# A 384-token hybrid trunk step: small column groups as one 96-column operand, the router in four column groups, attention scores over 128 rows

**Trace summary.** The page is one execution under the profiler, slowest core; times in us unless marked ns, Lnnn a source line. Parts: engine busy times, 40 slices in busy tenths (PEclk is TensorE's granted clock), DMA queues, the critical chain, the costliest instruction groups (busy, mean ns, idle before and its releaser), DMA issues. The chain is left out here.

```text
span 2746.3 us, 39870 instructions
## 1 busy us (share of the span) xinstructions
PE 2482.5 (90%) x16940; PEld 1530.3 (56%) x16940; DVE 902.2 (33%) x1540; ACT 517.9 (19%) x964; POOL 95.5 (3%) x64
## 2 busy tenths in 40 slices
PE   6999999889989988999479999998898999799993
PEld 3546654554577555555345466546545775555552
DVE  2246412431558222111212553124406582311102
ACT  2133302310133021101020332022102230210100
POOL 0000000100022000000000000001000210000000
PEclk8999999999979989999789999998999899799996
DMA  7221053103411251999452211321143012539992
GB/s 244 99 103 62 1 184 107 47 31 126 154 42 47 92 220 69 407 419 414 163 195 87 93 61 62 138 92 46 62 150 126 20 57 83 215 137 411 417 388 100
DMA packets 144997, 409.94 MB, mean 149 GB/s; under 512 B 9447, under 2 KB 37095, under 8 KB 136105
## 3 DMA queue, kind: packets, MB, share of 16 engines
q1 hardware_dynamic: 128744, 388.37, 37.4%
q10 hardware_dynamic: 14336, 12.59, 1.4%
q0 software_dynamic: 1728, 6.29, 0.7%
HBM read 388.59 MB, written 18.64 MB: 148 GB/s over the span
## 5 line engine op out<-in xcount | busy, mean ns | idle before, releaser
L296 PE MATMUL ps<-hT,ring 128*128 128x384 f32 x1344 | 460.8, 503 | 25.7 <-ACT hT L417 12.1
L296 PEld LDWEIGHTS ps<-hT,ring 128*128 128x128 f32 x1344 | 262.1, 197 | 211.2 <-issue 38.8
L296 PE MATMUL ps<-ring,hT 128*128 128x512 f32 x768 | 336.8, 599 | 3.9 <-PEq L1197 3.9
L296 PE MATMUL ps<-arena,ring 128*128 128x384 f32 x768 | 251.3, 489 | 12.1 <-DVE arena L479 8.1
L296 PEld LDWEIGHTS ps<-ring,hT 128*128 128x128 f32 x768 | 147.2, 192 | 192.6 <-issue 191.5
L296 PEld LDWEIGHTS ps<-arena,ring 128*128 128x128 f32 x768 | 146.0, 191 | 115.5 <-issue 16.6
L1666 PE MATMUL ps<-ring,arena 128*32 128x256 f32 x3072 | 169.1, 380 | 4.6 <-DVE arena L1878 4.6
L328 PE MATMUL ps<-cst,arena 128*128 128x128 f32 x492 | 88.2, 336 | 92.6 <-DVE arena L1918 33.5
L1666 PE MATMUL ps<-arena 128*32 128x256 f32 x3072 | 169.1, 380 | 0.0
L328 PEld LDWEIGHTS ps<-cst,arena 128*128 128x128 f32 x492 | 71.4, 174 | 122.2 <-DVE arena L1918 36.0
L1666 PEld LDWEIGHTS ps<-ring,arena 128*32 128x32 f32 x3072 | 97.9, 110 | 71.7 <-DVE arena L1878 5.8
(11 more groups left out here) (267 smaller groups left out, 2641.2 us busy)
## 6 DMA issues: line engine op xcount, KB each, us to landing
ring<-in_e_w SPq DMA_DIRECT2D x48, 2048.0 KB, 14.4
arena<-in_e_w SPq DMA_DIRECT2D x48, 2048.0 KB, 15.4
ring<-in_w_in SPq DMA_DIRECT2D x36, 2048.0 KB, 8.5
ring<-in_w_ada SPq DMA_DIRECT2D x24, 2048.0 KB, 7.9
ys_rows<-arena ACTq DMA_DIRECT2D x128, 96.0 KB, 9.7
ring<-in_a_wo SPq DMA_DIRECT2D x4, 2048.0 KB, 11.6
ring<-in_b_wo SPq DMA_DIRECT2D x4, 2048.0 KB, 8.4
ring<-in_c_wo SPq DMA_DIRECT2D x4, 2048.0 KB, 8.5
```

Of the source, the lines that this page charges most:

```text
L296: ins = pe.matmul(out, a, b, start=(i == 0), stop=(i == len(pairs) - 1))
```

**Timings so far.**

- time, median of 3: 2749.82 us (2743.71 to 2752.22)
- the profiled execution: 2748.14 us, its span 2746.3 us
- TensorE matmul busy: 2482.5 us, 90% of the span
- TensorE weight load busy (overlaps matmul): 1530.3 us, 56%
- VectorE / ScalarE / GpSimd busy: 902.2 / 517.9 / 95.5 us
- mean granted TensorE clock: 0.936 of full speed
- DMA: 409.94 MB, mean 149 GB/s

**Computes.**

```python
h = rmsnorm(x) * (1 + scale1) + shift1
u = split_proj(h, w_in)          # among its columns: shared rotary key (32),
                                 # SSD step (2 x 16), GLA gate rank (2 x 16)
q, k = ...                       # 16 heads of 64 + 32 = 96 features
o_a  = attend(q, k, v)           # softmax(q k^T) v, context tokens read context only
x   += gate1 * (mixture of the three branches) @ w_out

h = rmsnorm(x) * (1 + scale2) + shift2
scores = sigmoid(h @ router_w)   # 16 experts; top group, then top 2 in it
x += gate2 * moe(h, scores)      # each expert: silu(h w1) * (h w3), then w2
```

**Change tried.** There are four parts. The rotary key and step columns (64), formerly three token-major groups of eight matmuls, join the gate columns (32) in one feature-major group of eight matmuls with 96 columns; VectorE copies 64 of its rows to memory and three transposes bring them to tokens. The router's eight products run feature-major in four column groups of 32, are copied by ScalarE, and one matmul for each token tile against `fold` adds the four groups and turns them. The attention scores contract over 128 rows, of which the last 32 are zeros written by GpSimd. The router weights are padded to 32 columns, and their load now stands behind the first three weight loads.

```diff
-        rw = sb("rw", [P, KD, NE])
+        rw = sb("rw", [P, KD, 32])
@@ first block, SyncE
-                sp.dma_start(rw[:, :, :], router_w.rearrange("(k p) e -> p k e", p=P)).then_inc(sem["xin"], 16)
                 load_weights(sp, 0, 0, RING)
+                sp.wait_ge(*following(sp, "cond_clear"))
+                sp.dma_start(rw[:, :, 0:NE], router_w.rearrange("(k p) e -> p k e", p=P)).then_inc(sem["xin"], 16)
                 sp.wait_ge(sem["xin"], 64)
@@ first block, VectorE
+                dve.memset(rw[:, :, :], 0.0)
@@ projections, TensorE
-                    out = claim(pe, "krdt")
-                    for t in range(NT):
-                        ins = matmuls(pe, out[:, 64 * t:64 * t + 64],
-                                      [(hT[:, k, tok(t)], wsm[:, k, 0:64]) for k in range(KD)])
-                    ins.then_inc(*makes("krdt"))
-                    out = claim(pe, "low")
-                    matmuls(pe, out[0:2 * RANK, 0:T], [(wsm[:, k, 64:96], hT[:, k, :]) for k in range(KD)]
+                    matmuls(pe, claim(pe, "low")[0:96, 0:T], [(wsm[:, k, :], hT[:, k, :]) for k in range(KD)]
                             ).then_inc(*makes("low"))
                     ...
                     square_sum(pe, "nckv", sq2, KVL // P, [("ckv", j) for j in range(KVL // P)])
+                    pe.wait_ge(*read("low"))
+                    out = claim(pe, "krdt")
+                    for t in range(NT):
+                        ins = pe.transpose(out[:, 64 * t:64 * t + 64], small_f[0:64, tok(t)], ident[0:64, 0:64])
+                    ins.then_inc(*makes("krdt"))
                     token_major(pe, W_BQ, "bq")
@@ projections, VectorE: the two copies out of krdt move behind cqn_ready
+                    dve.tensor_copy(lowT[0:2 * RANK, :], bank("low")[64:96, 0:T]).then_inc(*counts("dve_step"))
                     dve.wait_ge(*counted("dve_step"))
+                    dve.tensor_copy(small_f[0:64, :], bank("low")[0:64, 0:T]).then_inc(*reads("low"))
@@ attention, TensorE
-                        pe.matmul(out[:, 0:P * (k1 - k0)], head_qT[0:QK, h % 2, tok(t)],
-                                  head_kT[0:QK, h % 2, P * k0:P * k1], start=True, stop=True).then_inc(*makes(("s", i)))
+                        pe.matmul(out[:, 0:P * (k1 - k0)], head_qT[:, h % 2, tok(t)],
+                                  head_kT[:, h % 2, P * k0:P * k1], start=True, stop=True).then_inc(*makes(("s", i)))
                     ...
+                    pe.wait_ge(*following(pe, "pad_clear"))
@@ attention, GpSimd
+                    pool.memset(head_qT[QK:P], 0.0)
+                    pool.memset(head_kT[QK:P], 0.0).then_inc(*counts("pad_clear"))
@@ experts, TensorE
+                    out = claim(pe, "parts")
+                    for i in range(2):
+                        for g in range(4):
+                            ins = pe.matmul(out[32 * g:32 * g + 32, 0:T], rw[:, 2 * g + i, :], hT[:, 2 * g + i, :],
+                                            start=(i == 0), stop=(i == 1))
+                    ins.then_inc(*makes("parts"))
+                    for q in range(2):
+                        transposed(pe, ("ht", 0, q), [hT[:, 4 * q + i, tok(0)] for i in range(4)])
+                    pe.wait_ge(*read("parts"))
                     out = claim(pe, "route")
                     for t in range(NT):
-                        ins = matmuls(pe, out[:, NE * t:NE * t + NE], [(hT[:, k, tok(t)], rw[:, k, :]) for k in range(KD)])
+                        ins = pe.matmul(out[:, NE * t:NE * t + NE], rstd[:, tok(t)], fold[:, 0:NE], start=True, stop=True)
                     ins.then_inc(*makes("route"))
-                    for t in range(NT):
+                    for t in range(1, NT):
@@ experts, ScalarE
+                    act.wait_ge(*made("parts"))
+                    act.activation(rstd[:, :], bank("parts")[:, 0:T], ACT.Copy).then_inc(*reads("parts"))
+                    act.wait_ge(*read("parts"))
```

More of the change, by code:

```diff
@@ L125, in trunk_kernel @@
             "yoff_ready", "y_ready", "merged_ready", "chosen_ready", "iota_in", "sums_ready", "cleared", "starts_ready", "picked", "tokens_in", "hidden_ready", "moe_ready", "stored",
-            "sil_ready", "slots_ready", "rows_ready",
+            "sil_ready", "slots_ready", "rows_ready", "pad_clear",
             "act_step", "dve_step", "pool_step")
@@ L556, in trunk_kernel @@
         sq_heads = carve(24320, H_A, QK)
+        small_f = carve(25856, T)
         rope_tmp = carve(20992, 4, H_A, ROPE // 2)
@@ L732, in _ @@
                     norm_dve(dve, 0)
-                    dve.wait_ge(*made("krdt"))
-                    s = bank("krdt")[:, 0:NT * 64].rearrange("p (t c) -> p t c", c=64)
-                    dve.tensor_copy(dtraw[:, :, :], s[:, :, 32:64]).then_inc(*counts("dve_step"))
+                    dve.wait_ge(*made("low"))
+                    dve.tensor_copy(lowT[0:2 * RANK, :], bank("low")[64:96, 0:T]).then_inc(*counts("dve_step"))
                     dve.wait_ge(*counted("dve_step"))
[L737 to L740, removed]
+                    dve.tensor_copy(small_f[0:64, :], bank("low")[0:64, 0:T]).then_inc(*reads("low"))
                     dve.wait_ge(*read("low"))
@@ L750, in _ @@
                     dve.wait_ge(*counted("cqn_ready"))
+                    dve.wait_ge(*made("krdt"))
+                    s = bank("krdt")[:, 0:NT * 64].rearrange("p (t c) -> p t c", c=64)
+                    dve.tensor_copy(dtraw[:, :, :], s[:, :, 32:64]).then_inc(*counts("dve_step"))
+                    dve.wait_ge(*counted("dve_step"))
+                    dve.tensor_copy(kr[:, 0:NT, :], s[:, :, 0:32]).then_inc(*reads("krdt"))
+                    dve.wait_ge(*read("krdt"))
                     root_mean(dve, "nckv", KVL)
@@ L875, in _ @@
                             weigh_values(i - 1)
+                @block.gpsimd
+                def _(pool):
+                    pool.memset(head_qT[QK:P], 0.0)
+                    pool.memset(head_kT[QK:P], 0.0).then_inc(*counts("pad_clear"))
                 @block.scalar
```

**After the run.** Run time stayed within half a per cent, down by 0.19%.

| | before | after |
|---|---|---|
| time, median of 15 runs each | 2748.9 us (2742.52 to 2752.22) | 2743.27 us (2735.89 to 2745.57) |
| ratio after / before | | 0.9981, 95% interval 0.9974 to 0.9989 |
| span of the profiled execution | 2746.3 us | 2742.6 us |
| TensorE matmul busy | 2482.5 us | 2454.6 us |
| mean granted TensorE clock | 0.936 | 0.940 |

The kernel became 5.6 us faster, 0.2%: a real difference, but within the 0.3% to which the forecast gave a chance of 0.41; it held a larger gain to be likelier (0.50). TensorE's busy time fell by 28 us, five times as much as the time.

The account below looks back on a forecast made before the run. TensorE was taken to bound the kernel where three parts of the change act, loads at the start. Small group -10, router -9, scores -2.5 and start +13 sum to -8.5 us, giving 2741 us, range 2730 to 2753.

Parts of the forecast that it names:

- The small group: Small group in each layer: 96 columns cost what 32 did, three transposes add 0.4 us; 5 us a layer saved, 10 in all.
- The router: Router matmuls up to the experts' start: 10.42 us become 5.9 with four column groups; 4.5 us a layer saved, 9 in all.
- The scores: Attention scores over 128 rows: whether 96 rows cause the gap behind each score was open; half counted, 2.5 us saved.
- The ceiling of 5 us: Attention scores: the most that 96 scores could give back, with successors starting after 0.70 us where 0.65 is needed.
- The start: Kernel start: router weights behind 6.3 MB land near 25 us instead of 9.5; 16 us, 2.75 comes back, 13 lost.
- The strongest way to the other side: Start costs all 16 us; stages behind small groups and router turn gains into waits for weights, giving 2762 us.
- The sum: Whole kernel: -10 - 9 - 2.5 + 13 = -8.5 us, close to the bound of 0.3%.

**Why the prediction was right in its direction and range, and where its terms missed.**

**The main cause.** The change saves time on TensorE's path in two places and gives most of it back at the start. By the two traces, the 96-column small group saves 5.2 us a layer and the four-group router 3.8 us a layer, 17.9 us in all; the router weights, whose load was put behind 6.3 MB of weight loads, arrive at 25.7 instead of 9.5 us, and the first projection starts 14.4 us later. 14.4 - 17.9 is -3.5 us, and the spans differ by -3.7 us; by the medians it is -5.6. With the router load alone put back ahead of the weight loads the kernel took 2728.34 us: 14.9 us under the changed kernel (2743.27), 19.8 us under the one before (2748.11, measured beside it). This shows the loss at the start by a run, and that the two gains together reach the end. Their shares are less sure: with the router's matmuls put back as well, so that only the 96-column group and the 128-row scores are left of the change, the kernel took 2740.41 us, 7.7 us under the one before instead of the 10.3 of the small-group stretches; in its trace the sorting matmuls and first expert products behind the router took 46.3 us a layer, 43.5 before the change, at a lower granted clock.

**The small group: right.** The forecast was 5 us a layer, on the ground that a float32 group of 384 columns takes the same time with 96 weight columns as with 32. It took 5.32 us with 96 and 5.35 with 32, and the three transposes 0.33 us from start to next start. VectorE's copies were done at 102.4 us, while TensorE ran the square sums up to 105.2 us.

**The router: mechanism right, size 1.5 us too large.** Forecast were 9 us for both layers, measured 7.5. The step that failed is the path behind the matmuls, where the forecast had nothing but the eight transposes and six short matmuls. The parts and first transposes came as priced, and the six short matmuls even faster (0.6 us instead of 1.3, at a granted clock of 1.00 where the price came from a stretch at 0.5), but ScalarE's sigmoid table load, 1.28 us, which used to run while TensorE worked on the router, now started only when the router's last matmul was done. With the copy of the parts moved from ScalarE to VectorE the load went back to right behind the scaling of `hT` at 1020.00 us, and the stretch from router to sorting shrank from 24.35 to 22.93 us. So ScalarE's copy ahead of the sigmoid exposed the table load; why the load does not stand ahead of the copy is open. The clock has a part of the same order: in the run with the router load early the stretch took 23.8 us instead of 24.35, as its first eight transposes ran at a granted clock of 0.80 instead of 0.53. Against the token-major router at that early start (28.3 us) the saving was then 4.5 us a layer, the size forecast, with the table load still exposed.

**The scores: wrong, 2.5 us forecast, nothing measured.** The step that failed was to give the row count half the blame for the 0.05 us gap behind each score. With 128 rows the successor of a 384-column score starts 0.70 us after it (256.36 to 257.06), with 96 rows put back 0.70 us as well (261.36 to 262.06), and the whole kernel then took 2744.43 us, within noise of 2743.27. The ceiling of 5 us was also too high: only 64 of the 96 scores have 384 columns, the form in which the gap was read, and 64 gaps of 0.05 us make 3.2 us. The Trainium skill, TensorE: Matmul & The Clock Gate, section "LDWEIGHTS (loading the stationary operand)", says that a weight load's time goes by its columns and not by the contracted rows. The trace agrees: the load for a score has a median of 190 ns at 96 rows and 192 ns at 128. The gap's own cause is open; a transpose follows each score in both forms.

**The start: right, 1.4 us short.** The forecast said a landing near 25 us, 16 us of delay and 2.75 us given back, 13 net. The landing came at 25.7, the delay was 16.2 us, the wait of 2.75 us did vanish, and 14.4 us were left. The 1.4 us beyond the forecast are mainly TensorE's clock: the first two modulation groups took 6.57 us instead of 5.21, at a mean granted clock of 0.55 of full speed in that stretch (1.2 GHz for most of it), where before it was 0.69. What set it is not shown: TensorE had been idle for 6.9 us ahead of them, 6.5 us before the change, and with the router load alone put back they took 5.72 us at 0.63 after 6.4 us. The load's place in the queue explains the landing: it went out at 10.3 us and took 15.4 us, against 7.2 ahead of the weights. The Trainium skill, DMA: Bandwidth & Descriptors, section "Queues, rings and completion order", states that each DMA engine takes the descriptors of a ring in their order; the trace agrees, as 64 KB issued behind 6.3 MB landed only when these had been moved, at 387 GB/s between 14 and 24 us.

**The strongest way to the other side** was that the start costs all 16 us and the gains turn into waits for weights in later stages, forecast at 2762 us (16 us on the span of 2746.3 us give that figure; on the time of 2749.82 they give 2766). It did not happen: with the router's matmuls alone put back as before (router load early in both) the kernel took 2740.41 instead of 2728.34 us, so the 4.5 us that the router saves in each layer there were not eaten by waits for weights, though the expert weights are the heaviest traffic of the kernel. Of the 12.1 us between these two runs, 8.9 are in the router stretches of the traces; the rest is the balance of stretches with the same instructions: the sorting matmuls and first expert products behind the router ran 2.9 us a layer slower at a lower granted clock with the token-major router, and a wait at the end was shorter.

**The sum** of the forecast, -8.5 us, was 2.9 us from the measured -5.6. Scores were counted 2.5 us too favourably, the router 1.5 and the start 1.4, some 5.4 together, of which the small group gives back 0.3; that makes about -3.5 us, as the steps in the traces do. The two profiled executions differ by 3.7 us, but this agreement is partly luck, as stretches with the same instructions moved by up to 2 us either way and cancelled. The medians differ by 2 us more than the two traces; executions of the changed kernel alone spread from 2735.89 to 2745.57 us. So the forecast time, 2741 us, came within 2.3 us of the measured one with terms that were 5 us too favourable, which is in part luck too.

**What to carry to other kernels.**

When a small load moves back in a queue, look for who waits on its semaphore: here 64 KB that nobody needed for a thousand microseconds shared one wait with the inputs of the first block, and cost 14 us. Both products with few output columns gained here when they were turned so that the tokens stream through them, one as a wider group (5.2 us a layer), one in column groups (3.8); what is worth counting is the stretch up to the consumer's start, with every engine that gets a new task in it. Padding the contraction of the scores from 96 to 128 rows brought nothing that shows. And a stretch that became shorter is not yet time at the end: the matmuls behind it can run at another granted clock, as with the copy moved to VectorE, where the first expert products of layer 1 took 12.11 us instead of 10.57.

**What was not expected of the hardware.**

ScalarE's table load ran ahead of the wait for its operand when the sigmoid was the next activation (1009.83 us, with the operand there at 1020.3), and behind that wait when a copy came in between (1023.78 us); the trace does not show whether the engine or the order of the instructions in the program places it there. And float32 matmuls in four column groups ran side by side even at the low clock: 16 instructions of 384 columns took 2.79 us at the router at a granted clock of 0.50, against 5.32 us for 16 such instructions in one group at 1.00.
